# A hybrid attention block on 8 cores: the last key group worked token tile by token tile, its last norm on VectorE and ScalarE, and a first unit that is loaded whole

## Chip, cores and metric

One Trainium2 chip, 8 cores; every core runs the same program on its own 64 of the 512 tokens. The time is that of the slowest core in microseconds (us), the median of several executions.

## What is computed

One layer on x of 512 x 2048, all in float32:

```
h = rmsnorm(x)
qa, ka, va, qb, kb, vb, f = split(h @ w_in)        # 8 + 8 heads
oa = rmsnorm(softmax(qa1 ka1) va - lam * softmax(qa2 ka2) va)     # q and k normed per map
ob = softmax(qb kb + cumulated log sigmoid(f)) vb                 # q and k normed per head
g  = sigmoid(h @ w_gate + b)
x  = x + (g_a * (oa @ w_a) + g_b * (ob @ w_b)) @ w_out
x  = x + relu(rmsnorm(x) @ w_up)^2 @ w_down
```

## The kernel before

Each core needs the keys of all 512 tokens, but queries, gates, output and MLP only for its own 64. The keys come in four groups of 512 columns (`kv`, b = 0 to 3). A group is eight units; a unit is 512 KB of weights (two row tiles of 128 x 512). To keep float32 accuracy, each unit is split into a high and a low part (ScalarE rounds `hi`, VectorE subtracts to `lo`), and TensorE adds three products per row tile and token tile (L1163 and L1164 with `hi`, L1169 with `lo`): 24 matmuls of 128x512 per unit, into four banks `kv_bank[0..3]`, one per token tile of 128. The 24 go over the four banks in turn, so all four are finished only at the end of a group's last unit.

The weights that only the own tokens need (`own` units: q, gate, the two branch projections, out, up, down) are also 512 KB each; a unit is a matmul pair at L1198. A fixed list of steps, made by `order_of_work`, sets the order on every engine: `OWN_BESIDE` says how many own units follow each key unit, `LAST_KEYS` does the same behind the last key unit: pairs of a count of own units and the step that follows them. Each engine walks this list and does its part of each step.

What a finished key group goes through: `kv_keep` (ScalarE copies the four banks to `k_tok`, L641), squares on GpSimd (L540), sums on VectorE (`k_sums`, L917), an inverse root by three Newton steps (`finish_root`, L528 to L533, on GpSimd, from a guess that VectorE makes at L879 to L881), scaling of the four token tiles (L550 on GpSimd; in the last group two of them on VectorE, L937), four transposes per head (`k_turn`, L1250), a copy to `k_t` (L697), `scores` (L1322, L1325), softmax on VectorE and ScalarE (L1031, L1034, L708, L1051), and `combine` (L1336), which turns the probabilities for the next stage. Groups 0 to 2 do this beside the key units of the next group. The last group has only own units beside it.

Then comes `z`: 16 steps that multiply x by the probabilities (L1222), each followed by the value product `v` (L1235). It starts when the last `combine` has been kept by ScalarE (L715) and VectorE (L1057). Behind it, branch projections, out, up and down stream through L1198.

Loads are issued by SyncE in list order (L481, L492) into 12 slots `raw`, and later into further slots `raw_more` over tiles that earlier stages have left. A load waits until the last user of its slot is done.

At the start, `split_first` loads x's first tile pair and the first key unit in halves (SyncE L452 and L454, ScalarE L757 to L765, VectorE L1089 to L1097), so that TensorE can begin with the first half. Before that it runs `WARMING` matmuls on zeros (L1348).

Of the kernel before, what the change touches and what calls it, by code (L numbers as in the profile page):

```python
# [6 lines left out]
F32 = mybir.dt.float32  # L7
# [3 lines left out]
ALU = mybir.AluOpType  # L11
# [46 lines left out]
def follows(kind, j, b):  # L58
# [7 lines left out]
    if kind == "out":  # L66
# [11 lines left out]
OWN_BESIDE = ((0, 0, 0, 0, 0, 0, 0, 1), (3, 4, 4, 4, 4, 4, 4, 4), (4, 4, 4, 4, 3, 3, 3, 3), (4, 3, 3, 3, 3, 4, 3, 3))  # L78

LAST_KEYS = ((0, ("k_sums", 3, 0)), (2, ("k_sums", 3, 1)), (0, ("combine", 5)), (0, ("k_scale",)),  # L80
             (5, ("k_turn", 3, 0)), (0, ("k_turn", 3, 1)), (0, ("k_turn", 3, 2)), (0, ("k_turn", 3, 3)),
             (0, ("scores", 10)), (1, ("scores", 11)), (0, ("combine", 6)), (1, ("combine", 7)))
# [122 lines left out]
LAST_TILE = ("combine", 7)  # L205

# [51 lines left out]
POOL_ROOTS = [s for s in STEPS if s[0] in ("x_stats", "q_norm") or (s[0] == "k_sums" and s[2] == 1)]  # L258
VECTOR_ROOTS = [s for s in STEPS if s[0] in ("oa_norm", "h2_norm")]
POOL_STEPS = 12  # L260
WARMING = 3
# [22 lines left out]
def build(nc, stream, pairs, x_tiles, x_rows, x_chunks, own_x, own_rows, columns, consts, triangle, w_forget,  # L284
          b_forget, b_gate, out):
    with ExitStack() as ctx:
# [42 lines left out]
        with ExitStack() as second:  # L329
# [35 lines left out]
        root_guessed, pool_newton, q_squared, tri_ready = map(sem, "root_guessed pool_newton q_squared tri_ready".split())  # L365
        kv_kept, k_squared, k_summed, k_scaled = map(sem, "kv_kept k_squared k_summed k_scaled".split())
# [81 lines left out]
        def _(sp):  # L448
            sp.dma_start(cols[:, :], columns).then_inc(cols_loaded, 16)
            first = (("x", 0), x_tiles[0], half_x_loaded), (("kv", 0, 0), stream[0], half_kv_loaded)  # L450
            for item, source, half_loaded in first:
                sp.dma_start(raw_of(item)[:, 0:N], source[:, 0:N]).then_inc(half_loaded, 16)  # L452
            for item, source, _ in first:
                sp.dma_start(raw_of(item)[:, N:W], source[:, N:W]).then_inc(loaded(item)[0], 16)  # L454
            for n, item in enumerate(ITEMS):
                if item in (("x", 0), ("kv", 0, 0)):
                    continue
# [58 lines left out]
        def _(pool):  # L516
# [25 lines left out]
            def k_norm(step):  # L542
# [4 lines left out]
                for t in range(2 if g == KV_BLOCKS - 1 else TB):  # L547
# [16 lines left out]
            for step in STEPS:  # L564
# [17 lines left out]
        def _(act):  # L582
# [171 lines left out]
            def split_first():  # L754
                x, kv = raw_of(("x", 0)), raw_of(("kv", 0, 0))
                act.wait_ge(half_x_loaded, 16)
                nc.scalar.activation(h_tile(HIGH, 0), x[:, 0:N], ACT.Copy, scale=cols[:, C_MIX:C_MIX + 1]  # L757
                                     ).then_inc(half_hi, 1)
                act.wait_ge(half_kv_loaded, 16)
                nc.scalar.activation(hi[:, 0, 0:N], kv[:, 0:N], ACT.Copy).then_inc(half_hi, 1)  # L760
                act.wait_ge(*loaded(("x", 0)))
                nc.scalar.activation(h_tile(HIGH, 1), x[:, N:W], ACT.Copy, scale=cols[:, C_MIX + 1:C_MIX + 2]
                                     ).then_inc(x_hi, 1)
                act.wait_ge(*loaded(("kv", 0, 0)))
# [729 lines left out]
```

## Time and profile before

| | |
|---|---|
| time, median of 3 runs | 869.5 us (868.92 to 870.14) |
| the profiled execution: its own time, its span on the slowest core (core 2) | 871.45 us, 869.7 us |
| spans of the 8 cores | 860.9 to 869.7 us |
| TensorE matmul busy | 710.1 us (82%) |
| VectorE, ScalarE, GpSimd busy | 143.9, 149.9, 58.8 us |
| moved by DMA | 268.44 MB, mean 309 GB/s |

A busy share is an average over stages that have different limits, so it is read by stage: which engine or transfer a stage waits for. The line of 40 slices on the profile page gives each slice (21.7 us here) a digit, the busy share in tenths.

### The profile page before, as it was taken

The page shows a single profiled execution, that of the slowest core. Times are in us where ns is not written, and L with a number is a line of the kernel's source. Part 1 is how long each engine was busy: PE and PEld are TensorE (multiplying, and loading weights), DVE is VectorE, ACT ScalarE, POOL GpSimd, SP SyncE. Part 2 cuts the span into 40 slices and gives each one's busy share as a digit, 9 for nine tenths or more (in the row PEclk, how much of TensorE's full clock was granted, in tenths as well). Part 3 has the DMA queues.
Part 4 walks back from the last instruction along what each step waited for, and adds up shares of the span by engine and source line. Part 5 has one row for each costly group of instructions (what it writes and reads, how often), then busy time and mean ns, then how long its engine had stood idle before and what let it go on. Part 6 is the DMA issues. An engine that isn't in the chain of part 4 may idle for free.

```text
span 869.7 us, 8300 instructions; the slowest of 8 cores (860.9 to 869.7 us)
## 1 busy us (share of the span) xinstructions
PE 710.1 (82%) x3500; PEld 352.4 (41%) x3500; DVE 143.9 (17%) x276; ACT 149.9 (17%) x253; POOL 58.8 (7%) x123
## 2 busy tenths in 40 slices
PE   7999999999999979999999756666666666656665
PEld 4875565556656538888333111111111111111111
DVE  3433023433453231100211000000000000000000
ACT  4542024223244224322100000000000000000000
POOL 0003211240130220000000000000000000000000
PEclk8999999999999999999999999999999999999999
DMA  8999588765689998698999999999999999999996
GB/s 254 325 324 327 208 268 275 292 242 211 239 280 308 341 341 270 235 321 297 324 338 343 340 316 344 341 343 321 344 342 344 327 344 345 346 326 340 346 343 234
DMA packets 48758, 268.44 MB, mean 309 GB/s; under 512 B 5712, under 2 KB 5840, under 8 KB 25808
## 3 DMA queue, kind: packets, MB, share of 16 engines
q1 hardware_dynamic: 48720, 267.90, 91.1%
q8 instruction: 28, 0.46, 0.2%
q14 instruction: 10, 0.08, 0.0%
HBM read 267.35 MB, written 0.52 MB: 308 GB/s over the span
## 4 chain that ended last, share of the span: by engine, by line
DMA 49%; PE 41%; issue 6%; POOL 2%; DVE 1%; ACT 1%; SPq 0%; POOLq 0%; ACTq 0%
DMA raw_more<-in_pairs 31%; DMA raw<-in_pairs 15%; PE own_bank L1198 10%; PE kv_bank L1222 7%; PE kv_bank L1163 5%; PE kv_bank L1164 5%; PE kv_bank L1169 5%; PE scratch L1235 3%; DMA raw<-in_stream 3%; PE kv_bank L1198 2%; PE scratch L1250 1%; PE scratch L1274 1%; POOL k_tok L550 1%; PE scratch L1314 0%; POOL k_sq L540 0%
## 5 line engine op out<-in xcount | busy, mean ns | idle before, releaser
L1198 PE MATMUL own_bank<-raw,own_st 128*64 128x512 f32 x432 | 101.8, 601 | 9.2 <-DMA raw<-in_pairs 7.5
L1163 PE MATMUL kv_bank<-hi,h 128*128 128x512 f32 x256 | 104.0, 406 | 4.3 <-ACT hi L760 4.3
L1164 PE MATMUL kv_bank<-hi,h 128*128 128x512 f32 x256 | 101.6, 397 | 0.0
L1198 PE MATMUL own_bank<-raw_more,own_st 128*64 128x512 f32 x208 | 50.0, 603 | 21.1 <-DMA raw_more<-in_pairs 20.2
L1198 PE MATMUL own_bank<-raw_more,u_st 128*64 128x512 f32 x176 | 42.6, 604 | 26.4 <-DMA raw_more<-in_pairs 26.4
L1169 PE MATMUL kv_bank<-lo,h 128*128 128x512 f32 x256 | 63.2, 389 | 0.0
L1198 PE MATMUL kv_bank<-raw_more,u_st 128*64 128x512 f32 x168 | 40.7, 605 | 24.2 <-DMA raw_more<-in_pairs 24.2
L1163 PEld LDWEIGHTS kv_bank<-hi,h 128*128 128x128 f32 x256 | 49.1, 192 | 27.2 <-issue 10.5
L839 DVE TENSOR_TENSOR lo<-raw,hi 128x1024 fp32r<-128x1024 f32 x31 | 38.1, 1229 | 128.6 <-ACT hi L600 128.6
L1198 PE MATMUL kv_bank<-raw_more,own_st 128*64 128x512 f32 x152 | 37.5, 606 | 22.0 <-DMA raw_more<-in_pairs 21.8
L1198 PEld LDWEIGHTS own_bank<-raw,own_st 128*64 128x64 f32 x432 | 27.5, 136 | 67.1 <-issue 48.6
L1164 PEld LDWEIGHTS kv_bank<-hi,h 128*128 128x128 f32 x256 | 49.1, 192 | 9.8
L600 ACT ACTIVATE hi<-raw 128x1024 fp32r<-128x1024 f32 x31 | 32.9, 1060 | 114.4 <-PE kv_bank L1169 113.4
L1169 PEld LDWEIGHTS kv_bank<-lo,h 128*128 128x128 f32 x256 | 48.1, 188 | 10.0
L1222 PE MATMUL kv_bank<-p_hi,h 128*128 128x512 f32 x192 | 51.1, 365 | 0.5 <-DVE p_lo L1057 0.5
L745 ACT ACTIVATE u_st<-scratch 128x512 f32<-128x512 f32 x8 | 4.8, 598 | 194.4 <-PE scratch L1250 194.4
L1222 PEld LDWEIGHTS kv_bank<-p_hi,h 128*128 128x128 f32 x192 | 33.8, 188 | 8.8 <-issue 3.7
L1198 PE MATMUL kv_bank<-raw,own_st 128*64 128x512 f32 x104 | 25.4, 605 | 14.7 <-DMA raw<-in_pairs 14.5
L1198 PEld LDWEIGHTS own_bank<-raw_more,own_st 128*64 128x64 f32 x208 | 13.2, 136 | 55.3 <-DMA raw_more<-in_pairs 30.0
L1198 PEld LDWEIGHTS own_bank<-raw_more,u_st 128*64 128x64 f32 x176 | 11.3, 136 | 57.7 <-DMA raw_more<-in_pairs 31.8
L1198 PEld LDWEIGHTS kv_bank<-raw_more,u_st 128*64 128x64 f32 x168 | 10.2, 136 | 54.7 <-DMA raw_more<-in_pairs 42.7
L727 ACT ACTIVATE z_t<-kv_bank,cols 128x512 f32<-128x512 f32 x32 | 22.1, 689 | 58.5 <-PE kv_bank L1222 58.5
(219 smaller groups left out, 601.4 us busy)
## 6 DMA issues: line engine op xcount, KB each, us to landing
raw_more<-in_pairs SPq DMA_DIRECT2D x117, 1024.0 KB, 33.0
raw<-in_stream SPq DMA_DIRECT2D x123, 512.0 KB, 8.0
raw<-in_pairs SPq DMA_DIRECT2D x61, 1024.0 KB, 33.0
raw<-in_x_rows SPq DMA_DIRECT2D x8, 512.0 KB, 17.7
raw<-in_x_tiles SPq DMA_DIRECT2D x7, 512.0 KB, 18.0
raw<-in_x_chunks SPq DMA_DIRECT2D x4, 512.0 KB, 8.1
raw_more<-in_stream SPq DMA_DIRECT2D x4, 512.0 KB, 7.6
gates<-in_b_gate SPq DMA_DIRECT2D x2, 512.0 KB, 14.3
```

Of the source, the lines that this page charges most:

```text
L550: pool.tensor_tensor(k, k, r, ALU.mult).then_inc(k_scaled, 1)
L600: nc.scalar.activation(hi[:, m % RING], raw_of(item), ACT.Copy).then_inc(hi_ready, 1)
L727: nc.scalar.activation(to[:, 2 * a:2 * a + 2], z_bank[i % 2][a][:, :].rearrange("p (q g k) -> p q g k", q=2, k=QT), ACT.Copy, scale=cols[: ...
L839: nc.vector.tensor_tensor(lo[:, m % RING], raw_of(item), hi[:, m % RING].bitcast(F32), ALU.subtract).then_inc(lo_ready, 1)
L1163: nc.tensor.matmul(kv_bank[t][:, :], h_tile(HIGH, k)[:, rows], high, start=(k == 0), stop=False)
L1164: nc.tensor.matmul(kv_bank[t][:, :], h_tile(LOW, k)[:, rows], high, start=False, stop=False)
L1169: done = nc.tensor.matmul(kv_bank[t][:, :], h_tile(HIGH, k)[:, P * t:P * (t + 1)], low, start=False, stop=(k == DT - 1))
L1198: done = nc.tensor.matmul(bank[rows, :], st[:, u], r[:, N * a:N * (a + 1)], start=(u == 0), stop=(u == units - 1))
L1222: last = nc.tensor.matmul(bank[:, to:to + QUARTER * n], st[:, at], p[:, of:of + QUARTER * n], start=(k == 0), stop=(k == len(parts) - 1), ...
L1235: done = nc.tensor.matmul(bank[rows, at:at + HD], z_t[:, i % 2, of:of + T], r[:, HD * h:HD * (h + 1)], start=(i == 0 and h < 2), stop=(i = ...
L1250: return nc.tensor.transpose(bank[0:width, at:at + tokens], rows, ident[0:tokens, 0:tokens])
L1274: last = nc.tensor.matmul(bank[0:2 * H, :], wf_st[:, k], h_tile(part, k), start=(part == HIGH and k == 0), stop=(part == LOW and k == DT - 1))
```

## The change

It makes four edits.

1. **The last unit of each key group goes token tile by token tile**: TensorE does all six matmuls of token tile 0, then of tile 1, and so on, and reports each tile (`tile_done`); ScalarE copies each bank as it is reported. The unit now waits for its `lo` before its first matmul.
2. **The last group's inverse root** is made on VectorE (`rsqrt`, twelve steps) instead of on GpSimd. Its four token tiles are scaled by VectorE (tiles 0, 1) and ScalarE (tiles 2, 3, eight copies of 128x128 with a scale) instead of VectorE (two tiles) and GpSimd (two tiles).
3. **The order**: `LAST_KEYS` and `OWN_BESIDE`. Six own units stand between the scaling and `combine` 5; the last of the four turns stands behind `scores` 10; the last gate unit stands before `combine` 7. One own unit moves from behind key unit (1,1) to behind (1,3).
4. **The first unit whole**: `split_first` and its half loads go; the first x tile pair and key unit are loaded and split like all others. `WARMING` goes from 3 to 4.

```diff
-OWN_BESIDE = ((0, 0, 0, 0, 0, 0, 0, 1), (3, 4, 4, 4, 4, 4, 4, 4), (4, 4, 4, 4, 3, 3, 3, 3), (4, 3, 3, 3, 3, 4, 3, 3))
+OWN_BESIDE = ((0, 0, 0, 0, 0, 0, 0, 1), (3, 3, 4, 5, 4, 4, 4, 4), (4, 4, 4, 4, 3, 3, 3, 3), (4, 3, 3, 3, 3, 4, 3, 3))
...
-WARMING = 3
+WARMING = 4
...
-            first = (("x", 0), x_tiles[0], half_x_loaded), (("kv", 0, 0), stream[0], half_kv_loaded)
-            for item, source, half_loaded in first:
-                sp.dma_start(raw_of(item)[:, 0:N], source[:, 0:N]).then_inc(half_loaded, 16)
-            for item, source, _ in first:
-                sp.dma_start(raw_of(item)[:, N:W], source[:, N:W]).then_inc(loaded(item)[0], 16)
...
+            def k_scale():
+                maps, width = maps_of(KV_BLOCKS - 1)
+                act.wait_ge(newton, RSQRT_STEPS * (VECTOR_ROOTS.index(LAST_SUMS) + 1))
+                for t in (2, 3):
+                    for m in range(maps):
+                        k = k_tok[:, t, width * m:width * (m + 1)]
+                        last = nc.scalar.activation(k, k, ACT.Copy, scale=k_stat[:, 5, maps * t + m:maps * t + m + 1])
+                    last.then_inc(k_scaled, 1)
...
             def kv_keep(g):
-                wait_all(act, used(("kv", g, KV_UNITS - 1)))
...
                 for t in range(TB):
+                    if t < TB - 1:
+                        act.wait_ge(tile_done, (TB - 1) * g + t + 1)
+                    else:
+                        wait_all(act, used(("kv", g, KV_UNITS - 1)))
...
-                guess_root(v)
+                if step == LAST_SUMS:
+                    rsqrt(step, v)
+                else:
+                    guess_root(v)
...
+                if u == KV_UNITS - 1:
+                    pe.wait_ge(lo_ready, m + 1)
+                    for t in range(TB):
+                        rows = slice(P * t, P * (t + 1))
+                        for i in range(KU):
+                            k, at = KU * u + i, slice(N * i, N * (i + 1))
+                            for part, moving in ((HIGH, hi), (LOW, hi), (HIGH, lo)):
+                                done = nc.tensor.matmul(kv_bank[t][:, :], h_tile(part, k)[:, rows],
+                                                        moving[:, m % RING, at], start=False,
+                                                        stop=(k == DT - 1 and moving is lo))
+                        done.then_inc(tile_done if t < TB - 1 else unit_used, 1)
+                    return
```

What the new table does behind the last key unit, on TensorE. L1198 (later L1192) are own units (x2 is one unit), L1336 (L1330) is `combine`, L1250 (L1244) a turn, L1322 and L1325 (L1316 and L1319) are `scores`. Before:

```order
L1198 MATMUL own_bank<-raw,own_st 64x512 x6
L1336 MATMUL scratch1<-const,expd 128x2x4x16 x4
L1198 MATMUL own_bank<-raw,own_st 64x512 x4
L1198 MATMUL own_bank<-raw_more,own_st 64x512 x4
L1198 MATMUL own_bank<-raw,own_st 64x512 x2
L1250 MATMUL scratch2<-const,k_tok 128x128 x4
L1250 MATMUL scratch0<-const,k_tok 128x128 x4
L1250 MATMUL scratch1<-const,k_tok 128x128 x4
L1250 MATMUL scratch2<-const,k_tok 128x128 x4
L1322 MATMUL scratch0<-f_parts,pick 128x512
L1325 MATMUL scratch0<-k_t,q_fox 64x512 x2
```

and with the change:

```order
L1192 MATMUL own_bank<-raw,own_st 64x512 x10
L1192 MATMUL own_bank<-raw_more,own_st 64x512 x4
L1330 MATMUL scratch1<-const,expd 128x2x4x16 x4
L1192 MATMUL own_bank<-raw,own_st 64x512 x2
L1244 MATMUL scratch2<-const,k_tok 128x128 x4
L1244 MATMUL scratch0<-const,k_tok 128x128 x4
L1244 MATMUL scratch1<-const,k_tok 128x128 x4
L1316 MATMUL scratch2<-f_parts,pick 128x512
L1319 MATMUL scratch2<-k_t,q_fox 64x512 x2
L1244 MATMUL scratch0<-const,k_tok 128x128 x4
L1192 MATMUL own_bank<-raw,own_st 64x512 x2
```

Ten own units and `combine` 5 stand ahead of the first turn in both; `combine` 5 moved behind nine of them, and the fourth turn behind the first scores.

On VectorE, from the end of the sums (L917, later L915) to the scaling (L937 in both). L1057 is the low part of `combine` 5. Before:

```order
L917 TENSOR_REDUCE k_stat<-k_sq 128x4 x4
L923 SCALAR_TENSOR_TENSOR k_stat<-k_stat,x_eps 128x16
L879 TENSOR_SCALAR k_stat<-k_stat 128x16
L880 TENSOR_SCALAR k_stat<-k_stat 128x16
L881 TENSOR_SCALAR k_stat<-k_stat 128x16
L1057 TENSOR_TENSOR p_lo<-scratch,p_hi 128x8x32
L1057 TENSOR_TENSOR p_lo<-scratch,p_hi 128x4x32
L937 TENSOR_TENSOR k_tok<-k_tok,k_stat 128x512 x2
```

and with the change, from the last Newton step on:

```order
L863 TENSOR_TENSOR k_stat<-k_stat 128x16
L864 TENSOR_TENSOR k_stat<-k_stat 128x16
L865 SCALAR_TENSOR_TENSOR k_stat<-k_stat 128x16
L937 TENSOR_TENSOR k_tok<-k_tok,k_stat 128x512 x2
L1057 TENSOR_TENSOR p_lo<-scratch,p_hi 128x8x32
L1057 TENSOR_TENSOR p_lo<-scratch,p_hi 128x4x32
L1031 SCALAR_TENSOR_TENSOR expd<-const,scratch 128x512
```

The root now stands whole on VectorE, and `combine` 5's low part behind the scaling.

On ScalarE, between the copies of the last group (L641, later L647) and the copies of the turned keys (L697, later L703), with the change:

```order
L647 ACTIVATE k_tok<-kv_bank 128x512 x4
L636 ACTIVATE k_tok<-k_tok,k_stat 128x128 x8
L721 ACTIVATE p_hi<-scratch 128x8x32
L721 ACTIVATE p_hi<-scratch 128x4x32
L703 ACTIVATE k_t<-scratch 128x512 x4
```

The eight scaled copies of L636 are new there; the rest stood in this order before.

## Rows read from the trace of the kernel before

**Rows 1.** The profile page: DMA in 40 slices of 21.7 us, busy share in tenths.

```profile
DMA  8999588765689998698999999999999999999996
```

**Rows 2.** Stretches of core 2: engines' busy us (instructions), granted clock, DMA share, GB/s.

```profile
402.00:408.00 6.00, 6.00 (x54) 4.86 (x52) 0.00 (x0) 1.38 (x2) 0.00 (x0) 1.00 0.62 224
...
414.00:840.00 426.00, 294.38 (x1262) 83.88 (x1262) 19.09 (x48) 9.97 (x17) 0.00 (x0) 1.00 1.00 338
```

**Rows 3.** Spans and mean granted clock of the slowest and the fastest core.

```profile
core 2: 869.7 us, clock 0.994
...
core 5: 860.9 us, clock 0.990
```

**Rows 4.** Timeline of TensorE, core 2, behind the last key unit: start, us, engine, line, [wait].

```profile
296.86 1.94 PE L1198 MATMUL own_bank<-raw_more,own_st 128*64 128x512 f32 x8
...
301.30 0.66 PE L1336 MATMUL scratch<-const,expd 128*128 128x128 f32 x4
...
309.88 2.83 PE L1250 MATMUL scratch<-const,k_tok 128*128 128x128 f32 x16 [3.48 <-POOL k_tok L550]
...
317.99 0.63 PE L1336 MATMUL scratch<-const,expd 128*128 128x128 f32 x4 [0.88 <-DVE expd L1051]
...
320.87 0.63 PE L1336 MATMUL scratch<-const,expd 128*128 128x128 f32 x4 [1.25 <-DVE expd L1051]
...
322.99 0.94 PE L1222 MATMUL kv_bank<-p_hi,h 128*128 128x512 f32 x4 [0.49 <-DVE p_lo L1057]
```

**Rows 5.** Timeline of core 5, the same turns and the same start of z.

```profile
302.61 1.97 PE L1250 MATMUL scratch<-const,k_tok 128*128 128x128 f32 x16 [3.48 <-POOL k_tok L550]
...
314.22 0.94 PE L1222 MATMUL kv_bank<-p_hi,h 128*128 128x512 f32 x4 [0.49 <-DVE p_lo L1057]
```

**Rows 6.** Timeline of the other engines, core 2, behind the last key unit.

```profile
296.96 2.06 ACT L641 ACTIVATE k_tok<-kv_bank 128x512 f32<-128x512 f32 x4 [3.39 <-PE kv_bank L1169]
...
297.64 4.03 POOL L540 TENSOR_TENSOR k_sq<-k_tok 128x512 f32<-128x512 f32 x4 [40.56 <-ACT k_tok L641]
...
301.70 0.69 DVE L917 TENSOR_REDUCE k_stat<-k_sq 128x4 f32<-128x512 f32 x1 [0.31 <-POOL k_sq L540]
...
306.69 2.14 DVE L937 TENSOR_TENSOR k_tok<-k_tok,k_stat 128x512 f32<-128x512 f32 x2 [3.08 <-POOL k_stat L533]
```

**Rows 7.** Timeline of VectorE, core 2: first and last of the twelve steps of an inverse root.

```profile
414.77 0.17 DVE L861 TENSOR_SCALAR o_stat<-o_stat 128x4 f32<-128x4 f32 x1
...
416.95 0.16 DVE L867 SCALAR_TENSOR_TENSOR o_stat<-o_stat 128x4 f32<-128x4 f32 x1
```

**Rows 8.** Timeline of core 2 at the start.

```profile
10.38 0.63 ACT L760 ACTIVATE hi<-raw 128x512 fp32r<-128x512 f32 x1 [2.93 <-DMA raw<-in_stream]
11.03 0.72 ACT L762 ACTIVATE h<-raw,cols 128x512 fp32r<-128x512 f32 x1
...
11.06 0.80 PE L1163 MATMUL kv_bank<-hi,h 128*128 128x512 f32 x1 [4.26 <-ACT hi L760]
...
14.31 1.41 DVE L829 SCALAR_TENSOR_TENSOR h<-raw,cols,h 128x512 fp32r<-128x512 f32 x2 [1.16 <-ACT h L589]
...
19.53 0.39 PE L1163 MATMUL kv_bank<-hi,h 128*128 128x512 f32 x1
```

**Rows 9.** The first matmuls of units 0 and 1 on core 1, timeline.

```profile
7.86 0.50 PE L1163 MATMUL kv_bank<-hi,h 128*128 128x512 f32 x1 [1.06 <-ACT hi L760]
...
13.43 0.39 PE L1163 MATMUL kv_bank<-hi,h 128*128 128x512 f32 x1
```

**Rows 10.** The start on core 6, timeline.

```profile
8.96 0.50 PE L1163 MATMUL kv_bank<-hi,h 128*128 128x512 f32 x1 [2.29 <-ACT hi L760]
...
10.13 0.63 PE L1163 MATMUL kv_bank<-hi,h 128*128 128x512 f32 x1
```

**Rows 11.** TensorE's waits on core 2 for own weights, 5 to 335 us: total, times, longest.

```profile
PE own_bank L1198 <- DMA raw<-in_stream: 1.7, 3, 0.8
```

**Rows 12.** The chain that ended last, in order of time: the load behind those waits.

```profile
50.53 17.72 DMA raw<-in_stream
```

More of the change, by code:

```diff
@@ L205 @@
 LAST_TILE = ("combine", 7)
+LAST_TURN = ("k_turn", KV_BLOCKS - 1, 3)
 UNDER_RING, UNDER_H, UNDER_K = 2 * RING, 2 * KV_UNITS, 4
@@ L256 @@
 assert SCRATCH_OF["ob_turn",] % SCRATCH == 1
-POOL_ROOTS = [s for s in STEPS if s[0] in ("x_stats", "q_norm") or (s[0] == "k_sums" and s[2] == 1)]
-VECTOR_ROOTS = [s for s in STEPS if s[0] in ("oa_norm", "h2_norm")]
+LAST_SUMS = ("k_sums", KV_BLOCKS - 1, 1)
+POOL_ROOTS = [s for s in STEPS if s[0] in ("x_stats", "q_norm") or (s[0] == "k_sums" and s[2] == 1 and s != LAST_SUMS)]
+VECTOR_ROOTS = [s for s in STEPS if s == LAST_SUMS or s[0] in ("oa_norm", "h2_norm")]
 POOL_STEPS = 12
-WARMING = 3
+WARMING = 4
 QT = T // TB
@@ L546, in k_norm @@
                 finish_root(step, v)
-                for t in range(2 if g == KV_BLOCKS - 1 else TB):
+                for t in range(TB):
                     k = k_tok[:, t].rearrange("p (m c) -> p m c", c=width)
@@ L572, in _ @@
                         k_squares(step[1], 1)
-                    else:
+                    elif step != LAST_SUMS:
                         k_norm(step)
@@ L801, in _ @@
                     q_turn(step)
+                elif name == "k_scale":
+                    k_scale()
                 elif name == "k_turn":
-                    k_turn(step)
+                    if step != LAST_TURN:
+                        k_turn(step)
                 elif name == "scores":
+                    if step[1] == 10:
+                        k_turn(LAST_TURN)
                     scores(step)
@@ L932, in k_scale @@
                 v = k_stat[:, :, 0:TB * maps]
-                dve.wait_ge(*root_done(("k_sums", g, 1)))
-                for t in (2, 3):
+                for t in (0, 1):
                     k = k_tok[:, t].rearrange("p (m c) -> p m c", c=width)
@@ L1148, in kv @@
                 m = KV_OF[step]
-                for i in range(KU):
-                    if m == 0 and i == 0:
-                        pe.wait_ge(half_hi, 2)
-                        pe.wait_ge(half_lo, 1)
-                    elif m == 0 or i == 0:
-                        pe.wait_ge(hi_ready, m + 1)
-                        if b == 0:
-                            pe.wait_ge(x_hi, u + 1)
-                            pe.wait_ge(x_lo, u + 1)
+                pe.wait_ge(hi_ready, m + 1)
+                if b == 0:
+                    pe.wait_ge(x_hi, u + 1)
+                    pe.wait_ge(x_lo, u + 1)
+                if u == KV_UNITS - 1:
+                    pe.wait_ge(lo_ready, m + 1)
+                    for t in range(TB):
+                        rows = slice(P * t, P * (t + 1))
[7 more added lines that the diff above has]
+                    return
+                for i in range(KU):
                     k, high = KU * u + i, hi[:, m % RING, N * i:N * (i + 1)]
```

44 lines of the change are left out of this document (7 added, 37 removed).

## The prediction

> **What bounds the kernel now.** I read the DMA line of the page first, then stretches, then TensorE's waits, then the timeline. In the DMA slices [rows 1] the reader sees a dip to 6 in slice 17 (348 to 370 us) and an 8 in slice 19 (391 to 413 us), and nothing under 9 behind it until the last slice. The stretches [rows 2] put the last gap at 402 to 408 us (share 0.62, so 0.38 x 6 = 2.3 us idle); from 414 to 840 us the transfers are busy throughout at 338 GB/s. So the end is the last moment at which transfers had to wait for a free slot, plus a fixed amount of data. Those slots come free as z and v go on, and z starts when the last `combine` is done. Two cores show that this holds one to one: core 2 starts z at 322.99 us and ends at 869.7, 546.7 us later [rows 3, 4]; core 5 starts at 314.22 and ends at 860.9, again 546.7 us later [rows 3, 5]. Ahead of z TensorE is the bound, so what I have to work out is how far z moves on core 2, the slowest.
>
> Ahead of z, TensorE stands still on core 2 in two places. Behind the last key unit it waits 3.48 us for the scaling of the keys, then 0.88, 1.25 and 0.49 us for the softmax [rows 4]. Early it waits 1.7 us for own weights [rows 11]. And at the start it begins only at 11.06 us [rows 8], where core 1 begins at 7.86 [rows 9].
>
> **Part 1, the last group's chain.** Before: the unit ends at 296.9; four copies take 2.06 us; four squares on GpSimd follow at 1.0 us each, to 301.7; the last sum, guess, GpSimd's root and the scaling end at 309.8 [rows 6]; the first turn starts at 309.88 [rows 4]. With the change, the tiles of the unit end a quarter of a unit apart (5.57 / 4 = 1.4 us, a unit being 13.43 - 7.86 on core 1 [rows 9]): 292.7, 294.1, 295.5, 296.9. The first three are copied and squared while the fourth is worked on (three squares from 293.2 at the earliest need 3.0 us). The fourth: copy 0.5, to 297.5; square 1.0 with its hand-over, to 298.7; sum 0.7, to 299.4, against 302.4 before. The root then costs VectorE one step and twelve more at (416.95 - 414.77) / 11 = 0.2 us [rows 7], to 302.0. Scaling: two tiles on VectorE at the 2.14 us that they took before [rows 6], at most to 304.2. ScalarE's eight copies of 128x128 are not in the rows; the nearest is the copy of 128x512 at 2.06 / 4 = 0.52 [rows 6], four times as wide, so at most 8 x 0.52 = 4.1, to 306.1, and not under nothing. I take 2.5, to 304.5.
>
> TensorE gets to the first turn later than that. Five own units took 301.30 - 296.86 = 4.44 [rows 4], 0.89 each. Nine of them bring it to 304.9, `combine` 5 (0.6) to 305.5, one more unit to 306.4. So the keys are scaled 0.3 to 1.9 us before TensorE asks, the 3.48 us wait is gone, and the turn starts at **306.4 instead of 309.88: 3.5 us earlier**. The cover is thus own units; if ScalarE's copies took over 0.54 us each, the wait would come back.
>
> **From the turn to z.** Core 2 needs 322.99 - 309.88 = 13.1 us [rows 4], core 5 only 314.22 - 302.61 = 11.6 [rows 5], with the same work: its 16 turns take 1.97 us, those of core 2 2.83. Core 2's clock fell to the lower of its two levels behind the 3.48 us wait, core 5's did not. Without that wait I take core 5's 11.6. The order inside changes little: three own units stand in this stretch in both versions. Scores 10 leave one turn (0.5) earlier but wait about 0.2 for ScalarE's copy of the second turned head: -0.3. VectorE, where the gate's last sum now stands ahead of `combine` 7's low part, does it while `combine` 7 is turned and copied, so that adds nothing. z starts at 306.4 + 11.6 - 0.3 = 317.7: **5.3 us earlier**.
>
> **What comes behind it.** With the last gate unit moved ahead of `combine` 7, no own unit lies between `combine` 7 and z. In the old order `combine` 7 came 2.9 us after 6 (320.87 - 317.99) and z 2.1 us after that [rows 4], both by VectorE's and ScalarE's chain. That chain stays. In the new order TensorE waits about 1.0 us, turns for 0.6, and waits 1.5: 2.6 idle out of 3.2 us. Waits of 1.06 us left the clock up on core 1 [rows 9]; 2.29 us made it fall soon after on core 6 [rows 10], seen in matmuls of 0.63 us. This stretch lies between. If the clock falls, z pays what core 2 paid against core 5, 13.1 - 11.6 = 1.5. Bounds 0 and +1.5; neither row is nearer, so I take **+0.8**.
>
> The Trainium skill, page "TensorE: Matmul & The Clock Gate", section "Part 4: PE-mode transpose", says that transposes do not count as activity for the clock as other matmuls do. By that the 3.2 us are one long pause. The turns on core 5 kept their clock behind a full pause, which speaks against it; what the rule would make of the time is the first rival.
>
> **Part 2, the start.** Before, core 2's first key half had landed by 10.38; a split of 0.63 let TensorE begin at 11.06 [rows 8]. Now the first 512 KB in the queue are all of x's first pair (before: one half of x and one of the keys), so I let x land at 10.38. ScalarE splits its two tiles in 0.72 each, VectorE makes their low part in 1.41 [rows 8], with 0.1 of hand-over: start at 13.3, **+2.2**. Low bound: x lands early, and the key unit, which now must be whole, sets the start: one more split of a half, 0.63, and whatever its second half takes to land; say +1.0. High bound: x's second half was split at 11.03 [rows 8], so x had landed whole by then: 11.03 + 1.44 + 1.41 + 0.1 = 14.0, +2.9. The fourth warm-up adds at most a third of the 6.8 us (11.06 - 4.26) in which three ended, so it ends by 9.1 and leaves 4 us idle, as the 4.26 us did before: the clock falls again, and unit 0 again takes 19.53 - 11.06 = 8.5 instead of 5.6 us. Term 0; bounds -2.9 (clock held) and up.
>
> Of these 2.2 us, 1.7 are paid already. The own units that TensorE waited 1.7 us for [rows 11] came with a load that was issued 17.7 us before it landed [rows 12], that is, behind a full queue: transfers set its landing, not TensorE. A TensorE that is 2.2 us late finds them there. **Net +0.5** (+2.2 if not). The price of SyncE falls by two issues, hidden by that queue.
>
> **Edits at nothing.** Tile order in groups 0 to 2: the same 24 matmuls, and the next group waits for no bank today; each `lo` is made a unit ahead. If a `lo` were late, that unit would pay it. The own unit moved behind (1,3) only trades places. GpSimd loses its last root, which nobody else waited for.
>
> **Sum.** -5.3 + 0.8 + 0.5 = -4.0 us. On the profiled execution (871.45, with a span of 869.7) that is 867.4; its time is 0.2% over the median of 869.5, which I take as the base: **865.5 us**. With the bounds: -5.3 + 0 + 0 (start +1.0, all covered) = 864.2, and -5.3 + 1.5 + 1.2 (start +2.9) = 866.9.
>
> **Rivals.**
> - *Clock falls ahead of z* (0.10) on the slowest core, since the turns of `combine` 7 don't hold it: the full 1.5 instead of 0.8: 866.2. For it: 2.6 us idle out of 3.2. Against: the longest single wait is 1.5.
> - *Start not covered* (0.12): the own weights come later too, since the slots of the first loads come free later. +1.7: 867.2. For it: SyncE does wait for splits. Against: 17.7 us of queue.
> - *Clock held at the start* (0.08): the fourth warm-up bridges the pause. -2.9: 862.6. Against: core 6 fell after 2.29 us.
> - *Scaling still late* (0.05): the change does not remove its wait, since ScalarE's copies take 0.7 us each: scaled at 307.6, +1.2: 866.7.
> - *Transfers set the end anyway* (0.07): z's 5.3 us and the start are both hidden: 869.5. Against: two cores 8.8 us apart at z are 8.8 apart at the end.
> - *Slower* (0.06): the start loses the clock for longer. A unit at the low level costs 5.6 us more. Core 2 lost 2.9 in unit 0; if units 0 and 1 both ran low it would lose 11.1, that is 8.2 more: 865.5 + 8.2 = 873.7. It decides once more than 6.9 us (2.9 + 4.0) are lost, over 1.2 units at the low level. Against: core 2, which paused longest, lost 2.9 in its unit, half of what a whole low unit would cost.
>
> **How the numbers follow.** The forecast, 864.2 to 866.9, has 0.52. The range of eight in ten takes in the first four rivals and leaves out the last two and the tails: 862.4 to 868.0. A measurement of this kernel tells about 0.2% (1.7 us) from no change: below 867.8 is faster. The forecast, the first, third and fourth rival and most of the second lie there: 0.82. Same: 0.07 of hidden gain and the tails, 0.11. Slower: 0.06 and a tail, 0.07.
>
> **What would show it.** Right: no wait of the first turn for scaling; z about 5 us earlier against the end of the last key unit; the same gaps in the transfers, only shorter; a first matmul near 13 us on a late core and 10 on the others; little or no wait for own weights near 65 us. Wrong: an end that does not follow z; a first turn that waits for ScalarE; a low granted clock across z's first steps on all cores (then 866.2); the own weights still waited for.

## The result: 885.0 us, 1.7% slower, and the profile after

| | before | after |
|---|---|---|
| time, median of 4 | 869.26 us (868.92 to 870.14) | 885.01 us (881.75 to 887.41) |
| ratio, 95% interval | | 1.0173 (1.0129 to 1.0217) |
| forecast | | 865.5 us (862.4 to 868.0) |

The forecast was a gain of 4 us; the measurement is a loss of 16. The ratios here and below are taken over the executions that count as undisturbed ("none" where too few were left), and in both of those that the kernel after has here, cores 0 and 1 show a lower clock too. The first view is the list of spans and mean granted clocks of the kernel after; [rows 3] have two of those of before, whose eight cores lay at 0.990 to 0.997.

```profile
core 0: 885.5 us, clock 0.961
core 1: 885.6 us, clock 0.963
core 2: 863.4 us, clock 0.994
core 3: 862.3 us, clock 0.991
core 4: 875.6 us, clock 0.964
core 5: 878.6 us, clock 0.960
core 6: 883.3 us, clock 0.962
core 7: 883.4 us, clock 0.964
```

The reader is to see two kernels in one. Cores 2 and 3 end at 863 us, a little under the 865.7 that the prediction gave the slowest core (869.7 - 4.0). The pairs 0 and 1, 4 and 5, 6 and 7 end 12 to 23 us later, at a mean clock of 0.96. In the other three executions it was cores 0 and 1 alone: 880.9 and 879.8, 885.5 and 882.6, 880.0 and 878.2 us, while the other six ended at 856.7 to 866.0.

Where is that clock lost? The next view is of stretches. A line has the stretch, its length, then the busy us and instructions of PE, PEld, DVE, ACT and POOL, then granted clock, DMA share and GB/s. First core 1.

```profile
10.00:14.00 4.00, 4.00 (x19) 3.32 (x18) 2.66 (x4) 2.40 (x3) 0.00 (x0) 1.00 1.04 330
14.00:18.00 4.00, 4.00 (x17) 3.30 (x16) 2.65 (x4) 3.06 (x5) 0.00 (x0) 0.82 0.96 311
18.00:100.00 82.00, 82.00 (x310) 56.63 (x309) 25.82 (x46) 28.97 (x46) 14.33 (x32) 0.81 0.94 300
100.00:170.00 70.00, 69.79 (x279) 41.85 (x279) 17.63 (x32) 17.35 (x27) 8.29 (x17) 0.81 0.77 214
170.00:178.00 8.00, 8.00 (x33) 5.31 (x30) 2.66 (x8) 0.00 (x0) 5.35 (x15) 0.84 0.80 206
178.00:290.00 112.00, 111.31 (x516) 67.18 (x515) 46.00 (x81) 39.96 (x69) 21.22 (x37) 1.00 0.84 254
```

And core 3, the same view:

```profile
10.00:14.00 4.00, 3.54 (x10) 2.85 (x11) 3.22 (x4) 3.25 (x5) 0.00 (x0) 0.66 1.04 344
14.00:18.00 4.00, 4.00 (x18) 3.24 (x17) 1.97 (x3) 0.90 (x3) 0.00 (x0) 0.92 1.00 315
18.00:100.00 82.00, 82.00 (x362) 56.39 (x362) 28.00 (x47) 32.17 (x50) 14.36 (x32) 1.00 0.90 303
```

On core 1 the granted clock is 0.81 from about 14 to 178 us, then 1.00 again under work that is as dense as before. That is neither of the two levels that the prediction reckoned with. TensorE is busy all the time on both cores (82.00 of 82 us), so the clock goes straight into the time: between 18 and 100 us core 1 has 310 matmuls in the record where core 3 has 362. z starts at 334.7 us on core 1 and at 314.1 on core 3, as the first row of z on each shows below; the ends are 885.6 and 862.3. Core 3 was at half clock for about 3 us at the start and lost no more.

```profile
334.66 0.93 PE L1216 MATMUL kv_bank<-p_hi,h 128*128 128x512 f32 x4 [1.50 <-DVE p_lo L1057]
...
314.11 0.93 PE L1216 MATMUL kv_bank<-p_hi,h 128*128 128x512 f32 x4 [1.49 <-DVE p_lo L1057]
```

The late part of the change is seen on core 2, which kept its clock there. TensorE behind the last key unit (start, us, [wait]), as [rows 4] of before:

```profile
293.71 1.94 PE L1192 MATMUL own_bank<-raw_more,own_st 128*64 128x512 f32 x8
...
303.18 1.53 PE L1244 MATMUL scratch<-const,k_tok 128*128 128x128 f32 x12
305.16 0.47 PE L1316 MATMUL scratch<-f_parts,pick 40*128 40x512 f32 x1 [0.45 <-ACT k_t L703]
...
312.84 0.63 PE L1330 MATMUL scratch<-const,expd 128*128 128x128 f32 x4 [0.71 <-DVE expd L1051]
...
314.96 1.37 PE L1216 MATMUL kv_bank<-p_hi,h 128*128 128x512 f32 x4 [1.50 <-DVE p_lo L1057]
```

The same stretch on ScalarE, VectorE and GpSimd, as [rows 6]:

```profile
293.81 0.60 ACT L647 ACTIVATE k_tok<-kv_bank 128x512 f32<-128x512 f32 x1 [0.76 <-PE kv_bank L1146]
299.00 2.45 ACT L636 ACTIVATE k_tok<-k_tok,k_stat 128x128 f32<-128x128 f32 x8 [4.59 <-DVE k_stat L865]
...
295.56 0.69 DVE L915 TENSOR_REDUCE k_stat<-k_sq 128x4 f32<-128x512 f32 x1 [0.67 <-POOL k_sq L533]
...
298.80 0.17 DVE L865 SCALAR_TENSOR_TENSOR k_stat<-k_stat 128x16 f32<-128x16 f32 x1
299.00 1.30 DVE L937 TENSOR_TENSOR k_tok<-k_tok,k_stat 128x512 f32<-128x512 f32 x2
...
291.00 3.18 POOL L533 TENSOR_TENSOR k_sq<-k_tok 128x512 f32<-128x512 f32 x3 [37.06 <-ACT k_tok L647]
294.49 1.04 POOL L533 TENSOR_TENSOR k_sq<-k_tok 128x512 f32<-128x512 f32 x1 [0.32 <-ACT k_tok L647]
```

The first turn at 303.18 waits for nothing; the wait of 3.48 us is gone. The keys are scaled at 299.00 + 2.45 = 301.45, 1.7 us before TensorE asks. From the last key unit's end to z it is 21.2 us, where it was 26.1 in [rows 4].

### The profile page after: what moved, and what is told of

It is laid out like the page before. It is cut to its first block, busy times and chain, and to the rows that moved or that the text cites. A ratio compares the mean times of both kernels' runs of the same rounds, so it can differ in the third digit from the quotient of the medians.

```text
span 885.6 us, 8306 instructions; the slowest of 8 cores (862.3 to 885.6 us)
## 1 busy us (share of the span) xinstructions
PE 730.1 (82%) x3502; PEld 365.4 (41%) x3502; DVE 144.8 (16%) x284; ACT 152.9 (17%) x260; POOL 54.0 (6%) x109
## 4 chain that ended last, share of the span: by engine, by line
PE 52%; DMA 46%; DVE 1%; issue 0%; ACT 0%; SPq 0%; DVEq 0%; ACTq 0%
DMA raw_more<-in_pairs 30%; DMA raw<-in_pairs 15%; PE own_bank L1192 14%; PE kv_bank L1216 7%; PE kv_bank L1157 7%; PE kv_bank L1158 6%; PE kv_bank L1163 6%; PE scratch L1229 3%; PE kv_bank L1146 3%; PE kv_bank L1192 2%; PE scratch L1244 1%; PE scratch L1268 1%; DMA raw<-in_x_tiles 1%; PE scratch L1308 0%; PE scratch L1319 0%
## 5 line engine op out<-in xcount | busy, mean ns | idle before, releaser
L1192 PE MATMUL own_bank<-raw,own_st 128*64 128x512 f32 x424 | 106.0, 637 | 8.9 <-DMA raw<-in_pairs 8.0
L1157 PE MATMUL kv_bank<-hi,h 128*128 128x512 f32 x224 | 94.7, 423 | 2.9 <-DVE h L827 2.9
L1158 PE MATMUL kv_bank<-hi,h 128*128 128x512 f32 x224 | 92.6, 413 | 0.0
L1192 PE MATMUL own_bank<-raw_more,own_st 128*64 128x512 f32 x216 | 52.2, 603 | 22.7 <-DMA raw_more<-in_pairs 22.7
L1192 PE MATMUL own_bank<-raw_more,u_st 128*64 128x512 f32 x176 | 42.6, 604 | 26.9 <-DMA raw_more<-in_pairs 26.9
L1163 PE MATMUL kv_bank<-lo,h 128*128 128x512 f32 x224 | 59.7, 412 | 0.0
L1192 PE MATMUL kv_bank<-raw_more,u_st 128*64 128x512 f32 x168 | 40.7, 605 | 23.0 <-DMA raw_more<-in_pairs 23.0
L1192 PEld LDWEIGHTS own_bank<-raw,own_st 128*64 128x64 f32 x424 | 28.7, 142 | 69.0 <-issue 54.0
L1157 PEld LDWEIGHTS kv_bank<-hi,h 128*128 128x128 f32 x224 | 45.6, 204 | 23.8 <-issue 11.4
L1192 PE MATMUL kv_bank<-raw_more,own_st 128*64 128x512 f32 x144 | 35.5, 607 | 19.9 <-DMA raw_more<-in_pairs 19.0
L1163 PEld LDWEIGHTS kv_bank<-lo,h 128*128 128x128 f32 x224 | 45.6, 204 | 9.4
L1158 PEld LDWEIGHTS kv_bank<-hi,h 128*128 128x128 f32 x224 | 45.8, 204 | 8.7
L1192 PE MATMUL kv_bank<-raw,own_st 128*64 128x512 f32 x112 | 27.3, 605 | 14.8 <-DMA raw<-in_pairs 14.8
L1192 PEld LDWEIGHTS own_bank<-raw_more,own_st 128*64 128x64 f32 x216 | 13.5, 136 | 58.2 <-DMA raw_more<-in_pairs 35.5
L1192 PEld LDWEIGHTS own_bank<-raw_more,u_st 128*64 128x64 f32 x176 | 11.2, 136 | 58.3 <-DMA raw_more<-in_pairs 33.6
L1192 PE MATMUL kv_bank<-raw,u_st 128*64 128x512 f32 x88 | 21.3, 604 | 14.2 <-DMA raw<-in_pairs 14.2
```

The source lines that it names most:

```text
L1157: nc.tensor.matmul(kv_bank[t][:, :], h_tile(HIGH, k)[:, rows], high, start=(k == 0), stop=False)
L1158: nc.tensor.matmul(kv_bank[t][:, :], h_tile(LOW, k)[:, rows], high, start=False, stop=False)
L1163: done = nc.tensor.matmul(kv_bank[t][:, :], h_tile(HIGH, k)[:, P * t:P * (t + 1)], low, start=False, stop=(k == DT - 1))
L1192: done = nc.tensor.matmul(bank[rows, :], st[:, u], r[:, N * a:N * (a + 1)], start=(u == 0), stop=(u == units - 1))
```

## The experiments

Theory **start** was: the first unit whole and the fourth warm-up bring the 0.81 stretch, and the late edits are worth their 4 to 5 us. Its rivals were **late edits** (the new order of matmuls lowers the clock), and **this chip** or **chance** (a pair drops to 0.81 whatever the kernel). The chips differed much from batch to batch; they are called A to E here; that of the first comparison has no letter. Two kinds showed:

- On chip B the kernel before mostly keeps its clock, as in the first comparison.
- On A, C, D and E all eight cores of every kernel that has a trace there drop to 0.81 for shorter stretches. The kernel before has no trace there, but its mean clocks are as low: 0.95 to 0.99 on most cores, and 0.92 on one die of E. The medians of before differ with them.

Medians of all executions in us; "over 885" counts executions that took longer than that, of all.

| kernel (run) | chip | this | before | ratio (95%) | over 885: this, before |
|---|---|---|---|---|---|
| late edits alone (e1) | A | 878.09 | 879.63 | 0.9971 (0.9954 to 0.9989) | 1 of 10, 0 of 31 |
| start alone (e2) | A | 880.27 | 879.63 | 1.0001 (0.9978 to 1.0023) | 1 of 10 |
| change, 3 warm-ups (e3) | A | 880.58 | 879.63 | 1.0006 (0.9985 to 1.0027) | 0 of 10 |
| late, halves, 4 warm-ups (e4) | A | 877.64 | 879.63 | 0.9974 (0.9953 to 0.9994) | 0 of 10 |
| change (f1) | B | 891.32 | 875.46 | none | 4 of 5, 1 of 20 |
| late edits alone (f2) | B | 873.04 | 875.46 | 0.9980 (0.9961 to 0.9998) | 0 of 10 |
| start alone (f3) | B | 885.82 | 875.46 | 1.0023 (0.9987 to 1.0060) | 3 of 6 |
| change, 0 warm-ups (f4) | B | 871.88 | 875.46 | 0.9952 (0.9933 to 0.9970) | 2 of 10 |
| change, 6 warm-ups (g1) | C | 875.96 | 875.92 | none | 1 of 4, 4 of 25 |
| late, halves, 0 warm-ups (g2) | C | 874.93 | 875.92 | 0.9971 (0.9942 to 1.0000) | 1 of 11 |
| change, 3 warm-ups (g3) | C | 874.51 | 875.92 | 0.9968 (0.9936 to 1.0001) | 0 of 10 |
| late, halves, 4 warm-ups (g4) | C | 872.22 | 875.92 | 0.9937 (0.9903 to 0.9971) | 2 of 11 |
| change, 6 warm-ups (h1) | D | 878.74 | 880.60 | 0.9990 (0.9975 to 1.0005) | 0 of 10, 6 of 31 |
| change, 3 warm-ups (h2) | D | 879.93 | 880.60 | 1.0003 (0.9979 to 1.0026) | 0 of 10 |
| late, halves, 4 warm-ups (h3) | D | 878.18 | 880.60 | 0.9968 (0.9943 to 0.9993) | 1 of 11 |
| change (h4) | D | 879.55 | 880.60 | 0.9969 (0.9938 to 0.9999) | 2 of 10 |
| late, halves, 4 warm-ups (i1) | E | 898.58 | 899.50 | none | all, all |
| change, 3 warm-ups (i2) | E | 899.97 | 899.50 | none | all |

**The late edits alone** (e1, f2). Edits 1 to 3 of the change, with the start of before:

```diff
-WARMING = 4
+WARMING = 3
...
-            for item in KV_IN_ORDER[0:AHEAD]:
+            split_first()
+            for item in KV_IN_ORDER[1:AHEAD]:
```

Expected of e1:

> The late edits alone (tile order, root and scaling, order behind the last key unit), with the start of the kernel before (halves, three warm-ups). Theory 'start' (the whole first unit and the fourth warm-up bring cores into unit 0 at full clock, and 0.81 follows for 160 us): no core shows 0.81, the median is 865.0 (863 to 866.5), z on the slowest core some 5 us earlier than before. Rival 'late edits' (the new order of matmuls lowers the clock): cores at 0.81 until about 177 us, 880 to 886. Rival 'this chip' (whatever runs on it shows 0.81): 0.81 here and in the kernel before on the same chip.

Expected of f2:

> The late edits alone once more. Both theories: faster than before by 0.3 to 0.6% (864 to 866.5 if before is at 869 here). Theory 'start' has this kernel apart from the change by 0.3% or more on the same chip; theory 'this chip' has the two within 0.1% (the start's +0.5 us).

The start theory missed on e1: all eight cores are at 0.956 to 0.969, and the kernel before is at 0.950 to 0.980 on that chip. Here is core 4 of e1 in stretches:

```profile
10.00:12.00 2.00, 2.00 (x8) 1.63 (x7) 1.61 (x3) 1.38 (x3) 0.00 (x0) 0.71 1.04 383
12.00:14.00 2.00, 2.00 (x6) 1.51 (x6) 1.15 (x2) 1.46 (x3) 0.00 (x0) 0.50 1.03 277
14.00:18.00 4.00, 4.00 (x19) 3.24 (x18) 2.90 (x4) 2.71 (x4) 0.00 (x0) 0.96 1.01 311
18.00:30.00 12.00, 12.00 (x47) 9.97 (x46) 5.28 (x6) 5.29 (x9) 0.00 (x0) 0.81 1.01 329
30.00:60.00 30.00, 30.00 (x116) 24.94 (x115) 11.51 (x12) 15.34 (x24) 2.08 (x2) 0.81 0.98 330
60.00:100.00 40.00, 40.00 (x163) 22.64 (x162) 10.00 (x28) 9.72 (x17) 12.33 (x30) 0.90 0.83 283
100.00:178.00 78.00, 77.32 (x353) 46.20 (x352) 25.32 (x47) 19.72 (x33) 13.75 (x32) 0.97 0.76 248
```

So chip A could not answer, beyond one thing: the late edits gain 0.3% even there. In f2 on chip B no pair of cores lost time: 10 of 10 executions took under 878 us, though two of them have a pair at a mean clock of 0.961 to 0.963. That speaks against the rival "late edits". The gain was 0.2%, under the expected 0.3 to 0.6%.

**The start alone** (e2, f3). The kernel before with edit 4 only: `split_first` and its half loads gone, `WARMING = 4`.

Expected of e2:

> The start alone (first unit whole, four warm-ups) in the kernel before, nothing late changed. Theory 'start': two or more cores at 0.81 from about 14 to 177 us, a median of 885 to 891 (the 885.0 of the change plus the late edits' 4 to 5 that are missing). Rival 'late edits': no 0.81, 869 to 871.

Expected of f3:

> The start alone in the kernel before, once more. Theory 'start': slower than before by 1.5% or more where before shows no 0.81. Theory 'this chip': within 0.2% of before (+0.5 us by the prediction's sum).

e2 on chip A: no difference. f3 on chip B: 3 of 6 executions over 885 us, each with one or two pairs 14 to 27 us behind (890.0 and 888.5 us at 0.96 for cores 6 and 7, where core 0 ended at 872.6). The other three are at 872.9 to 879.7.

**The change again** (f1, h4).

Expected of f1:

> The change itself once more, beside the kernel before on whatever chip this is. Theory 'start' (the whole first unit makes the lower clock of 0.81 likelier): slower than before on the same chip, by 1.0 to 1.8% where before shows no 0.81, by 0 to 0.4% where before shows it too. Theory 'this chip' (which core drops to 0.81 is the chip's and the moment's, whatever the kernel): faster by 0.3 to 0.6% where no core shows 0.81 in either, and same where both do.

Expected of h4:

> The change itself, beside the other three. Theory 'pair': on a chip where the kernel before keeps its clock, half of the executions or more with a longer pair; on a chip where every core drops to 0.81 for short stretches in the kernel before too, no more than there, and a time within 0.3% of before.

f1 on chip B repeats the first result: in 4 of 5 executions a pair is some 20 us or more longer, once cores 6 and 7 (889.5 and 886.5 us) and three times cores 2 and 3 (892.4 and 886.7; 886.1 and 887.6; 929.9 and 927.5 at 0.868). The fifth execution had no such pair, and it is the only one of the change in which no core is under 0.987. Four of its spans:

```profile
core 0: 866.5 us, clock 0.995
core 1: 866.9 us, clock 0.990
...
core 4: 865.0 us, clock 0.992
core 5: 865.5 us, clock 0.987
```

It took 868.69 us, where the kernel before has a median of 875.46 on that chip and never came under 872.97. On chip D, where before drops as well, the change (h4) comes out 0.3% faster. So "this chip" holds in this much: whether the change loses or gains was a matter of the chip.

**Which part of the start?** (e3, g3, h2, i2 against e4, g4, h3, i1.) The first four are the change with `WARMING = 3`; the others are the late edits with halves and `WARMING = 4`.

```diff
-WARMING = 4
+WARMING = 3
```

Expected of e3, g3, h2 and i2:

> The change with three warm-ups instead of four. Theory 'start' by the warm-up: with three, the pause ahead of unit 0 is some 2 us longer, late cores fall to the lower level there, no 0.81, 864 to 868. Theory 'start' by the whole load: all cores begin unit 0 in one piece as before, 0.81 on two or more cores, 880 to 887. Rival 'late edits': 0.81 here too.

> The change with three warm-ups, once more, for a chip that doesn't hold all its cores at 0.81. Theory 'pair', with the fourth warm-up as what did it: the pause ahead of unit 0 is about 1 us longer than with four, more cores fall to half there, pairs with both cores at full clock are rarer: 0 to 3 in 10 executions with a cost. With the whole load as what did it (both cores of a pair get their first unit at about the same time): 4 in 10 or more.

> The change with three warm-ups. If the fourth warm-up did it: 0 to 2 in 10 executions with a pair that is longer by 15 us or more, and the others 0.3 to 0.5% under before. If the whole load did it: 5 in 10 or more.

> The change with three warm-ups. On a chip where the kernel before keeps its clock: if the whole load did it, 4 in 10 executions or more with a longer pair; if the fourth warm-up did it, 0 to 1 in 10 and 0.3 to 0.5% under before. On a chip of the other kind: 0.2 to 0.4% over the kernel with halves and four warm-ups, as there so far.

Expected of e4, g4, h3 and i1:

> The late edits with the first unit in halves, but four warm-ups. Theory 'start' by the warm-up: 0.81 on two or more cores, 880 to 887. Theory 'start' by the whole load: no 0.81, 864 to 866. Rival 'late edits': 0.81 here too.

> The late edits with halves and four warm-ups, once more. Theory 'pair', with the fourth warm-up as what did it: the late core of a pair pauses 1 us less and keeps its clock more often: 3 in 10 executions or more with a cost. With the whole load as what did it: 0 to 1 in 10, and the median 0.2 to 0.6% under before on the same chip.

> The late edits with halves and four warm-ups. If the fourth warm-up did it: 5 in 10 executions or more with a longer pair. If the whole load did it: 0 to 1 in 10, and 0.3 to 0.6% under before. If it takes the two together: 0 to 2 here and in the change with three warm-ups.

> Late edits, halves, four warm-ups. On a chip where the kernel before keeps its clock: if the fourth warm-up did it, 4 in 10 executions or more with a pair 15 to 25 us longer; if the whole load did it, 0 to 1 in 10 and 0.3 to 0.7% under before. On a chip of the other kind: 0.3 to 0.6% under before, as there so far (0.9937, 0.9968, 0.9974).

All eight fell on chips of the second kind, where executions over 885 us are no more frequent than in the kernel before (0 of 30 and 3 of 32, against 10 of 87, E left out). So they do not answer the question. Beside it they give the price of the two together: halves with four warm-ups are 0.3% faster than the whole load with three on A, C and D alike, some 3 us. On D, with four warm-ups in both (h3, h4), the two loads are equal, so there the difference seems to go with the warm-up and not with the load. On E the two lie 0.15% apart, with one die at 0.92 in all executions of either and of the kernel before, so those two runs decide nothing.

**More or no warm-up** (g1, h1; f4, g2). `WARMING = 6` in the change; `WARMING = 0` in the change (f4) and with halves (g2). Theory **pair** was formed behind the batch on chip B, from the table of pairs below.

Expected of g1 and h1:

> The change with six warm-ups, so that hardly a core pauses ahead of unit 0. Theory 'pair' (two neighbouring cores, 0 and 1, 2 and 3, and so on, that both enter unit 0 at full clock are put to 0.81 for 160 us; a pair of which one fell to half there is not): nearly every execution has one pair or more with a mean clock of 0.96 and a span 15 to 25 us longer, median 885 to 895 on a chip whose kernel before is at 869 to 875. Rival 'chance' (0.81 comes at any time, whatever the start): as seldom as in the kernel before, 1 in 20 with a cost, and the median some 3 us under that of the change's undisturbed executions, since no unit runs at half: 863 to 870.

> The change with six warm-ups. Theory 'pair' (both cores of a pair at full clock in unit 0 brings 0.81 for the pair): on a chip where the kernel before keeps its clock, 8 in 10 executions or more with a pair 15 to 25 us longer at a mean clock of 0.96; median 885 to 895. Rival 'whole load alone': as often as the change, half to four fifths. Rival 'chance': 0 to 1 in 10.

Expected of f4 and g2:

> The change without any warm-up matmul. All cores should begin unit 0 at half clock. Theory 'start' (cores that begin dense work at full clock together are put to 0.81): the drop comes later or not at all, 866 to 872 at a chip with before at 869. Theory 'this chip': the half clock costs some 3 to 6 us in unit 0, and 0.81 comes or not as in the others of this batch.

> The late edits with the first unit in halves and no warm-up: every core enters unit 0 cold. Theory 'pair': no pair drops to 0.81 at the start, at most 1 in 10 executions with a cost, and the cold unit 0 costs the early cores 2 to 3 us that the own weights' wait takes back in part: 0.3 to 0.6% under before on the same chip, the same as the change without warm-ups or up to 1 us under it. Rival 'chance': the same number of disturbed executions as without warm-ups, 2 in 10.

The pair theory came from six profiles (before, after, f1 to f4). Those of f1 to f4 are of executions in which no pair lost time. How both cores of each pair entered unit 0 ("full", "half" for a clock that fell to half there, "cold" for f4, whose first matmul takes 0.77 us), and where 0.81 followed:

| | 0, 1 | 2, 3 | 4, 5 | 6, 7 |
|---|---|---|---|---|
| before | half, full | half, full | half, full | half, full |
| after | full, full: **0.81** | half, half | full, full: **0.81** | full, full: **0.81** |
| f1 | full, half | full, half | half, half | full, half |
| f2 | half, half | half, full | half, half | half, full |
| f3 | half, half | half, full | half, full | full, half |
| f4 | cold | cold | cold | cold |

Three pairs of 24 entered at full clock together, and just these three dropped. But g1 and h1, made to bring this about, fell on C and D, and there they came out as fast as the kernel before, with 1 of 14 executions over 885 us. The expectation of g1 missed; that of h1 was for a chip of the other kind. Core 4 of h1, whose pair entered at full clock:

```profile
12.00:14.00 2.00, 2.00 (x10) 1.67 (x9) 2.00 (x3) 1.74 (x3) 0.00 (x0) 1.00 1.21 317
14.00:18.00 4.00, 4.00 (x18) 3.31 (x17) 2.42 (x4) 2.12 (x3) 0.00 (x0) 0.89 0.90 317
18.00:30.00 12.00, 12.00 (x47) 10.02 (x46) 5.05 (x7) 5.73 (x9) 0.00 (x0) 0.81 1.01 335
30.00:60.00 30.00, 30.00 (x122) 23.97 (x121) 11.42 (x13) 16.26 (x26) 2.04 (x2) 0.90 0.99 332
60.00:100.00 40.00, 40.00 (x177) 23.57 (x177) 9.99 (x29) 8.84 (x16) 12.32 (x30) 1.00 0.83 275
```

The drop comes at the same place as in the change, but it is over by 60 us instead of 178 (shorter ones follow later). And in e1 above the drop comes to a core that had fallen to half before (0.50 from 12 to 14 us). On those chips, then, the state at the start doesn't decide whether 0.81 comes. Elsewhere the theory stands as a coincidence of three in three, all in the one profile of the first comparison, and not as shown: no traced pair of chip B entered at full clock together. f4 and g2, which enter cold, have 2 of 10 and 1 of 11 executions over 885 us: fewer than f1 and f3, not none.

Another count, for which nothing was expected beforehand, says more. A mean clock under 0.97 on both cores of a pair tells of a lower clock somewhere in the span, whether it cost time or not. On chip B this holds in 5 of 20 executions of the kernel before and 2 of 10 of the late edits alone, which load the first unit in halves; and in 4 of 5 of the change, 4 of 6 of the start alone and 8 of 10 of the change without warm-ups, which load it whole: 7 of 30 against 16 of 21. So on that chip the lower clock goes with the whole load even where no warm-up runs, while the time is lost mostly with four warm-ups (7 of 11 over 885 us, against 2 of 10 without). This points to the load as what brings the low stretch and leaves to the warm-ups whether it falls where it costs time; halves with four or with no warm-up never ran on B, so it isn't shown.

## Why the prediction was wrong, step by step

**The step that failed** is "The clock at the start, term 0", in Part 2. The prediction asked only whether the lower of two levels would last longer or shorter in unit 0 (bounds -2.9 and up), and its rival "Slower" priced half clock for over 1.2 units. What came was a third level, 0.81, on pairs of cores, for 160 us, and the term that was put at 0 cost the slowest core about 20 us. On a core that is hit, TensorE is the bound all that time, so z starts 20 us later and the end is 22 us later (core 0 of after against core 2: 334.6 against 315.0, 885.5 against 863.4). The time is that of the slowest core, so one pair of four is enough.

That the start brings it on a chip of the first kind is as far as the runs go: on chip B the two kernels with the whole first unit and four warm-ups took over 885 us in 7 of 11 executions, the kernel before and the late edits alone in 1 of 30. If the 8 were spread by chance over the 41, 7 or more would fall on those 11 about once in 9,500 times. Which of the two edits does it, and how, stays open; the runs meant to tell that met other chips, and only the count of low pairs above leans to the load. A low pair isn't rare in the kernel before either: on chip B, 5 of its 20 executions have a pair at 0.956 to 0.962, and 4 of those 5 lost nothing. One 160 us stretch at 0.81 makes a mean of 1 - 0.19 x 160/870 = 0.965, so by this estimate these had about one such stretch. Where it lay is not shown; behind z transfers set the pace and it could cost little there, but no trace caught one.

The Trainium skill, page "TensorE: Matmul & The Clock Gate", section "Seeing it yourself", tells of a peak-current limiter that takes a whole die to 13/16 of the clock once three of its cores run dense matmuls, and holds it while the load lasts. The level agrees (0.81), and in the profile after the four cores of die 1 (4 to 7) drop together at about 18 us. The rest doesn't agree: all four cores of die 0 (0 to 3) run the same dense work and only cores 0 and 1 drop, and at 178 us the clock is back while TensorE stays busy at 111.31 of 112 us. The profile of before has all eight cores dense and none at 0.81.

**What else the prediction said:**

- *Part 1, the chain.* First turn 9.5 us after the last unit (306.4 - 296.9): measured 9.5 (303.18 - 293.71). ScalarE's eight copies, taken as 2.5: 2.45; the rows had bounded them by 0 and 4.1 only, so this fit is luck. The root, taken as 0.2 a step: 0.21. The chain is right.
- *From the turn to z.* 11.3 forecast, 11.8 measured. TensorE waits 0.45, 0.71 and 1.50 us; the waits of 1.0 and 1.5 between the last `combine` and z were named. From unit to z it is 4.9 us less, not 5.3.
- *What comes behind it.* Taken as half of 1.5 us because the rows didn't decide. They still don't: with the same 1.50 us wait core 2 fell to half and core 4 did not. The Trainium skill's rule from the same page, section "Part 4: PE-mode transpose", that transposes do not count as activity for the clock, would have both fall; core 2 agrees, core 4 does not. By the clock of its rows (0.66 and 0.92 over 4 us each) the fall cost core 2 at most 1.7 us, what the rival "Clock falls ahead of z" had priced at 1.5. Stretches of core 2 and then of core 4, each around the start of z, with the first row of z on core 4:

```profile
310.00:314.00 4.00, 2.76 (x16) 1.00 1.01 338
314.00:318.00 4.00, 3.04 (x9) 0.66 1.01 336
318.00:322.00 4.00, 4.00 (x21) 0.92 1.03 348
```

```profile
329.00:333.00 4.00, 2.47 (x14) 1.00 1.01 344
333.00:337.00 4.00, 3.32 (x17) 1.00 0.99 336
...
333.68 0.94 PE L1216 MATMUL kv_bank<-p_hi,h 128*128 128x512 f32 x4 [1.50 <-DVE p_lo L1057]
```

- *The start.* 13.3 us forecast on core 2, with a low bound of 12.1; it was 10.60, earlier than before. Its rows show why:

```profile
6.45 1.33 ACT L582 ACTIVATE h<-raw,cols 128x512 fp32r<-128x512 f32 x2 [3.47 <-DMA raw<-in_x_tiles]
9.49 1.06 ACT L593 ACTIVATE hi<-raw 128x1024 fp32r<-128x1024 f32 x1 [1.71 <-DMA raw<-in_stream]
...
10.60 0.50 PE L1157 MATMUL kv_bank<-hi,h 128*128 128x512 f32 x1 [3.96 <-ACT hi L593]
```

  x had landed whole by 6.45, not at 10.38 as assumed from the first key half in [rows 8]; the key unit set the start, one split behind its landing at 9.49. The pause ahead of it was 3.96 us where it had been 4.26, and the clock of core 2 fell again, as forecast; core 3 paused 3.92 and fell too. The other six, which the prediction did not ask about, paused 1.7 to 3.2 us and kept full clock, and these are the ones that then dropped to 0.81. The wait of 2.29 us behind which core 6 fell before, used against "Clock held at the start", is no measure either: after the change the same core waited 3.18 us and did not fall. Over the eight cores the first matmul came 0.95 us later on the average (9.76 against 8.81) and closer together: 8.9 to 10.6, where it was 7.8 to 11.1.
- *The own weights.* "Paid already": core 2 waited 0.5 us for them instead of 1.7, core 3 not at all. The wait is shorter as forecast, but not for the reason given: TensorE began 0.46 us earlier there, not 2.2 later, and one own unit stands two key units further back. With the start alone, in f3, four cores still wait 0.8 to 2.4 us. That a late start finds the weights there is not shown.
- *The end follows z.* 546.7 us on both cores of before that were read; on all eight it is 543.7 to 548.1, and 541.9 (core 4) to 550.9 (core 1) after. So it holds within 5 us, not one to one, and the forecast was a change of 4.

**The sum, where no pair lost time.** On chip B, over executions whose eight spans lie within 17 us of each other, the mean span of a core is 869.7 us before (19 executions), 866.2 with the late edits alone (9), 870.5 with the start alone (3), 865.9 with the change without warm-ups (8) and 865.8 with the change (1). So the late edits are worth -3.5 us, the start +0.8, the two together -3.8 to -3.9; the forecast was -4.5, +0.5 and -4.0. That the sum agrees is in part luck: the stretch up to z gained 0.4 us less than forecast, and the start's +0.5 was made of a late first matmul and a paid wait on core 2, which did not come so. The time gains less than the mean core: with the late edits alone its median goes from 875.28 to 872.87 in these executions, 2.4 us, since it lies 5.6 us over the mean span before and 6.7 with them.

No version is shown to be best on every chip. The late edits with the old start gained 0.2 to 0.3% on both chips where they ran and lost no pair's time on B; with a fourth warm-up they gained 0.3 to 0.6% on three chips, but never ran on B.

## What to carry to other kernels

A chain behind a stage can be shortened as calculated, row by row, and the gain still be lost to a clock that another edit of the same change touches: price an edit to the start of dense work apart from the rest, and run it apart. On eight cores, read the list of spans and granted clocks first and compare the cores that kept their clock; when they land on the forecast and a pair lies 20 us behind, the fault isn't in the chain. And repeat on more than one chip before keeping a change worth half a per cent: the same change was 1.7% slower in one comparison and 0.3% faster on another chip.

## What the hardware showed that was not expected

- A third granted clock, 0.81, beside full and half.
- It can come to neighbouring cores alone (0 and 1, while 2 and 3 of the same die keep 1.00), for about 160 us, and end while TensorE stays as busy (111.31 of 112 us behind it).
- Chips differ: before has a median of 869 to 875 us where its cores keep their clock, 876 to 881 where all drop for short stretches, and 899.5 where one die stays at a mean of 0.92.
- The mean clock of a core doesn't give its span: on chip B a pair at 0.956 and 0.958 ended at 870.5 and 873.1 us, another at 0.960 and 0.962 at 893.0 and 892.6.
